# Task order at two places of a decoder step: later gates a column group ahead, gate sigmoid and first scores earlier

## The edit

In the later list, the gates of column group c+1 come before the branches of group c, so that four gates run before the first branch. In the projection list, two of three turns of key rows (`k_rows` 6 and 7) move ahead of the two `hidden` tasks of the compression. ScalarE takes the sigmoid of the sparse gates while TensorE computes `hidden` 0; VectorE waits for it only at the first sparse pair. TensorE starts its first four score products when ScalarE's projection tasks and `cmp_v` 0 are emptied, and waits for all of them after these.

```diff
--- before.py
+++ after.py
@@ -128,8 +128,9 @@
     t += [("dil_k", c) for c in range(6)]
     t += [("k_rows", c) for c in range(6)]
     t += [("nsa_q", c) for c in range(4)]
+    t += [("k_rows", c) for c in range(6, 8)]
     t += [("hidden", kv) for kv in range(2)]
-    t += [("k_rows", c) for c in range(6, 9)]
+    t += [("k_rows", 8)]
     t += [("cmp_k_T", 0), ("cmp_v", 0), ("cmp_v", 1)]
     return t
 
@@ -306,9 +307,11 @@
 def later_tasks():
 
     t = []
+    t += [("gate", (0, b)) for b in (1, 2)]
     for c in range(KC):
-        for b in (1, 2):
-            t += [("gate", (c, b)), ("branch", (c, b))]
+        if c + 1 < KC:
+            t += [("gate", (c + 1, b)) for b in (1, 2)]
+        t += [("branch", (c, b)) for b in (1, 2)]
     for x, i in enumerate(TILE_ORDER):
         t += [("mix", i)]
         if x:
@@ -1114,7 +1117,8 @@
                 mm.then_inc(filled, 1)
 
 
-            proj_all_emptied(pe)
+            pe.wait_ge(act_emptied, p_act)
+            proj_emptied(pe, "cmp_v", 0)
 
             def pair_scores(v, first, end):
 
@@ -1309,6 +1313,7 @@
                 mm.then_inc(early_filled, 1)
 
             pair_scores(0, 0, 4)
+            proj_all_emptied(pe)
             for step in range(N_PAIRS + 1):
                 if step < N_PAIRS:
                     pair_scores(step, 4, 6)
@@ -1589,7 +1594,8 @@
             for n, (kind, a) in enumerate(proj):
                 if not p_owner[n][0]:
                     continue
-                act.wait_ge(filled, n + 1)
+                if (kind, a) != ("hidden", 0):
+                    act.wait_ge(filled, n + 1)
                 if kind == "x_T":
                     i, h = a
                     m = token_rows(i)
@@ -1617,7 +1623,14 @@
                     last = nc.scalar.copy(halves(kT[:, a]), pair(n)[:, :, 0:HALF])
                 elif kind == "hidden":
                     if a == 0:
+                        for i in range(NT):
+                            proj_emptied(act, "rows", (0, i))
+                        nc.scalar.activation(nsa_gate[:, 0:QT, :], vtok[:, 0:QT, GATES:VW], ACT.Sigmoid)
+                        nc.scalar.activation(nsa_gate[0:NS, QT, :].rearrange("p (h b) -> p b h", b=3),
+                                             vtok[0:NS, QT, GATES:VW].rearrange("p (b h) -> p b h", b=3),
+                                             ACT.Sigmoid).then_inc(gates_ready, 1)
                         act.wait_ge(dve_emptied, p_owner[at["conv_b", 3]][1])
+                        act.wait_ge(filled, n + 1)
                     for g in range(2):
                         c0 = (NCMP + 1) * g
                         b = gelu_b[:, 2 * a + g:2 * a + g + 1]
@@ -1628,11 +1641,6 @@
 
 
             proj_all_emptied(act)
-
-            nc.scalar.activation(nsa_gate[:, 0:QT, :], vtok[:, 0:QT, GATES:VW], ACT.Sigmoid)
-            nc.scalar.activation(nsa_gate[0:NS, QT, :].rearrange("p (h b) -> p b h", b=3),
-                                 vtok[0:NS, QT, GATES:VW].rearrange("p (b h) -> p b h", b=3),
-                                 ACT.Sigmoid).then_inc(gates_ready, 1)
 
             def joint_exponential(v, r):
                 top, total, spare = pair_stat[v % 2]
@@ -2076,11 +2084,11 @@
                         last = v.tensor_copy(ynsaT[rows, :, c0:c0 + 16].rearrange("p j (n t) -> p j n t", n=2), got[:, g])
                 last.then_inc(dve_turned, 1)
 
-            dve.wait_ge(gates_ready, 1)
             dve.wait_ge(dil_tables_in, 48)
             dve.wait_ge(u_out, 32)
             for step in range(N_PAIRS + 1):
                 if step == N_DIL:
+                    dve.wait_ge(gates_ready, 1)
                     dve.wait_ge(nsa_tables_in, 16)
                 apart = step > N_DIL
                 if step < N_PAIRS:
```

## The computation

```python
z = x @ w_in                       # one projection, its columns split among mixers and gates
y_conv = short_conv(z)             # A
y_dil = dilated_attention(z)       # B: three head groups, softmax over their joint scores
y_nsa = sum(sigmoid(g_b) * attention_b(z) for b in (compressed, selected, window))   # C
# the compressed keys and values are gelu(blocks @ w1) @ w2 over 32-row blocks of rows
def merge_branches(parts, y_conv, y_dil, y_nsa, w_bc, w_bd, w_bn, w_o):
    g = sigmoid(parts['merge_gate']).reshape(..., 3, 1024)
    m = g[0] * (y_conv @ w_bc) + g[1] * (y_dil @ w_bd) + g[2] * (y_nsa @ w_bn)
    return m @ w_o
x = layer_norm(ALPHA * x + mix)
x = layer_norm(ALPHA * x + moe(x) + sigmoid(x @ ple_gate) * (p @ ple_proj))
```

## Baseline

| | us |
|---|---|
| median of 3 runs | 1323.15 (1321.58 to 1326.84) |
| profiled execution, its own time | 1324.31 |
| its span in the trace | 1322.6 |
| TensorE busy (PE) | 1264.3 (96%) |
| VectorE busy (DVE) | 339.0 (26%) |
| ScalarE busy (ACT) | 228.4 (17%) |
| chain that ended last | PE 86%, DMA 6%, DVE 4% |

### Profiler output for the unedited kernel

The page is one execution under the profiler, slowest core; times in us unless marked ns, Lnnn a source line. Parts: engine busy times, 40 slices in busy tenths (PEclk is TensorE's granted clock), DMA queues, the critical chain, the costliest instruction groups (busy, mean ns, idle before and its releaser), DMA issues.

```text
span 1322.6 us, 16002 instructions
## 1 busy us (share of the span) xinstructions
PE 1264.3 (96%) x6395; PEld 777.9 (59%) x6395; DVE 339.0 (26%) x1001; ACT 228.4 (17%) x550; POOL 103.7 (8%) x170
## 2 busy tenths in 40 slices
PE   7999999999989999999989999999998999999976
PEld 5777667778766667766667777444544443323322
DVE  2130002201176873222111111445311110202106
ACT  1001000000167883424100000001001010000002
POOL 1000001002040003030000000000310000000011
PEclk8999999999989999999999999999999999999998
DMA  9973233441312006554360300810559999999954
GB/s 274 123 144 70 86 118 111 127 117 42 103 69 63 1 2 200 155 178 128 93 197 0 127 1 0 297 73 17 171 188 356 326 324 366 378 358 396 398 222 166
DMA packets 127713, 217.13 MB, mean 164 GB/s; under 512 B 19360, under 2 KB 67424, under 8 KB 127477
## 3 DMA queue, kind: packets, MB, share of 16 engines
q1 hardware_dynamic: 113750, 179.78, 40.4%
q0 software_dynamic: 13888, 36.31, 10.9%
HBM read 192.28 MB, written 22.17 MB: 162 GB/s over the span
## 4 chain that ended last, share of the span: by engine, by line
PE 86%; DMA 6%; DVE 4%; SPq 2%; issue 1%; ACT 1%; POOL 0%; DVEq 0%; POOLq 0%; ACTq 0%
PE ps L1003 31%; PE ps L1449 11%; PE ps L630 10%; PE ps L1307 7%; PE ps L1458 5%; PE ps L1057 5%; PE ps L1137 3%; PE ps L1172 3%; PE ps L1148 3%; DMA arena<-expert_w_down_dram 2%; PE ps L1094 1%; DMA arena<-w_branch_nsa_dram 1%; PE ps L1242 1%; DMA arena<-c_pick_dram 1%; DMA arena<-c_neg_dram 1%
## 5 line engine op out<-in xcount | busy, mean ns | idle before, releaser
L1003 PE MATMUL ps<-arena 128*128 128x288 f32 x1696 | 417.1, 409 | 5.4 <-DMA arena<-w_branch_nsa_dram 4.6
L1003 PEld LDWEIGHTS ps<-arena 128*128 128x128 f32 x1696 | 323.3, 191 | 96.7 <-DMA arena<-w_branch_nsa_dram 5.1
L1449 PE MATMUL ps<-arena 128*32 128x512 f32 (+2 forms) x896 | 168.9, 595 | 1.8 <-DVE arena L2293 1.8
L630 PE MATMUL ps<-arena 128*128 128x512 f32 (+3 forms) x456 | 150.8, 542 | 1.9 <-DVE arena L2255 1.7
L1449 PEld LDWEIGHTS ps<-arena 128*32 128x32 f32 (+2 forms) x896 | 58.7, 130 | 108.2 <-issue 108.1
L630 PEld LDWEIGHTS ps<-arena 128*128 128x128 f32 (+1 forms) x456 | 66.9, 172 | 81.5 <-issue 80.2
L1307 PE MATMUL ps<-arena 128*128 128x288 f32 x384 | 99.0, 408 | 0.0
L1458 PE MATMUL ps<-arena 128*32 128x512 f32 (+2 forms) x448 | 87.6, 612 | 4.0 <-DMA arena<-expert_w_down_dram 3.7
L1307 PEld LDWEIGHTS ps<-arena 128*128 128x128 f32 x384 | 70.5, 190 | 20.0 <-issue 2.8
L1057 PE MATMUL ps<-arena 128*128 128x384 f32 (+1 forms) x192 | 63.9, 494 | 0.0
L1458 PEld LDWEIGHTS ps<-arena 128*32 128x32 f32 (+2 forms) x448 | 29.7, 132 | 54.7 <-issue 51.5
(11 more groups left out here) (266 smaller groups left out, 854.6 us busy)
## 6 DMA issues: line engine op xcount, KB each, us to landing
arena<-expert_w_gate_dram SPq DMA_DIRECT2D x16, 2048.0 KB, 12.9
arena<-expert_w_up_dram SPq DMA_DIRECT2D x16, 2048.0 KB, 14.2
arena<-expert_w_down_dram SPq DMA_DIRECT2D x16, 2048.0 KB, 14.2
arena<-w_in_dram SPq DMA_DIRECT2D x7, 1536.0 KB, 7.5
arena<-w_in_dram SPq DMA_DIRECT2D x10, 1024.0 KB, 12.2
y_d<-arena POOLq DMA_DIRECT2D x12, 512.0 KB, 7.9
arena<-x_prompt_dram SPq DMA_DIRECT2D x8, 512.0 KB, 8.9
arena<-w_in_dram SPq DMA_DIRECT2D x2, 2048.0 KB, 36.4
```

Source lines behind the costliest of these rows:

```text
L630: return lambda k: nc.tensor.matmul(product_rows(n, i, h)[:, 0:w], lhs(k)[:, i * P:i * P + m], rhs(k, h), start=(k == 0), stop=(k == chunk ...
L1003: mm = nc.tensor.matmul(bank(n, b)[:, 0:HALF], lhs(k), rhs[:, k, b * HALF:(b + 1) * HALF], start=(k == 0), stop=(k == chunks - 1))
L1449: mm = nc.tensor.matmul(ps[rows, up_bank(p, j), :], xgT[p % 3][:, k, rows], matrix(r, j)[:, k, :], start=(k == 0), stop=(k == KC - 1))
```

## Timing with the edit

Change in run time: -0.51%.

The changed kernel took 1319.63 us (median, 1314.85 to 1323.04), the kernel before 1324.54 us (1321.58 to 1326.84) in the same comparison. The ratio is 0.9949 with a 95% interval of 0.9935 to 0.9963: faster by 4.9 to 8.6 us.

The account below looks back on a forecast made before the run. TensorE was taken to bound both places, the chain of waits running through it apart from short gaps. The terms -4.6 - 1.7 + 0.4 - 1.8 gave -7.7 us, to 1315.5 us, range 1311.5 to 1320.5.

Parts of the forecast that it names:

- faster by over 0.5%: Whole kernel: the case that its time falls by more than 0.5%, chance 0.56.
- within 0.5%: Whole kernel: the case that its time stays within 0.5% of the kernel before, chance 0.40.
- The wait, 4.6 us: Between first gate and first branch: TensorE's 4.63 us standstill for branch weights goes, covered by the second gate's 8.03 us.
- the clock behind it, 1.7 us: After the gates' gap: granted clock of 0.59 for 3.6 us and 0.97 for 8 us costs 1.7 us, which should go.
- The longer loop over the sigmoid buffers: Gate stage: about 2.4 us for sum and sigmoid, hidden behind a 4.0 us sparse branch; costs 0.4 us once, at the end.
- The scores, 1.8 us: Start of the scores: VectorE's and TensorE's waits go, key rows give back some 0.2 us; gain 1.8 us on the path.
- VectorE's wait: Start of the scores: VectorE's 2.02 us between last copy and next work, held by the sigmoid, goes.
- the moved key rows: Where TensorE waits for the gelu: key rows leaving that place give back some 0.2 us of the scores' gain.
- the code behind: After the changed stages: transfers there are triggered by work done and move along, with no term of their own.

## Review

### Why the prediction was right

The forecast was a fall of 7.7 us to 1315.5 us, in a range of 1311.5 to 1320.5 us; measured were 1319.63 us, in the upper part of the range, and a ratio of 0.9949 (0.9935 to 0.9963), which is 4.9 to 8.6 us. The ratio forecast, 0.9942, lies inside. The interval has 0.5% inside it, so the measurement does not decide between "faster by over 0.5%" (given 0.56) and "within 0.5%" (given 0.40). Of the 4.1 us by which the median lies above the forecast, 1.4 us are the base: the kernel before took 1324.54 us beside it and not 1323.15 us. The other 2.7 us are not traced to a stretch.

**Main cause.** TensorE used to stand still for 4.63 us between the first gate and the first branch, until the branch weights had landed, and then ran at a lower clock. With the second gate in between it does neither: the stage from the first gate to the last sum fell from 178.40 to 172.52 us, and was 172.52 us in all three profiles with the new order of the gates. With that one gate moved and all others left in place, the stage took 171.82 us and the whole kernel 0.9940 (0.9914 to 0.9965) of the time before. With the new order of the gates alone it took 172.52 us, and the kernel 0.9926 (0.9906 to 0.9947), in another comparison than the 0.9949 of the whole change; so the ratios do not show that the part at the scores adds to the gates' gain.

**The wait, 4.6 us, and the clock behind it, 1.7 us.** The forecast was that both go once the second gate covers the landing, and both did. Nine products that only fill the wait, which itself stays, brought the granted clock behind it from 0.59 to 1.00 and the stage down by 1.86 us to 176.54 us, 1.69 us of it behind the wait. The transfers ran at 348 GB/s in both, so it is the idle time that costs the clock. That the size of 1.7 us fits so well is in part because it was read from the very profile that it is compared with: with the wait left in and only the scores moved, the clock behind it was 0.50 for 4 us and 0.76 for another 4 us, and cost 3.0 us. The Trainium skill, in "TensorE: Matmul & The Clock Gate", section "Part 1: The HAM clock gate", says that the array runs at 1.2 or 2.4 GHz according to how busy it has been; the trace agrees, with 0.50 (1.2 GHz) behind the idle time and 1.00 (2.4 GHz) where it was filled.

**The longer loop over the sigmoid buffers.** With the gates ahead, a gate's sigmoid must wait until VectorE's sum has freed its buffer. The forecast was that this hides behind the sparse branch and costs 0.4 us once, at the end. The trace has one wait of 0.44 us there and none before. So the lead of all other gates only cost: the stage with one gate moved was 0.70 us shorter than with all moved.

**The scores, 1.8 us.** The forecast was 2.0 us for VectorE's wait, less 0.2 us for the moved key rows. The size was nearly right: from the last copy of the projection to the first gate it took 286.11 us, and 286.01 us with only this part of the change, against 287.75 us in the mean of four profiles with the old order, which lie up to 1.1 us apart. That is 1.6 to 1.7 us, less 0.23 us that the key rows cost ahead of that copy. Only this part gave a ratio of 0.9975 (0.9959 to 0.9990).

The way there was not as told, and that the size came out is in part luck. VectorE begins 1.88 us earlier after its last copy, but the table of the exponential, which used to load beside the first scores, now loads behind the first maximum for 1.28 us, a cost that the forecast left out. So the first exponential is only 0.45 us earlier. Part of the rest came from VectorE's first scaling, which took 2.13 us beside GpSimd's clearing of memory (1.95 us in the three other profiles with the old order) and 1.26 us now. Counted from the last copy the scaling starts earlier than before (5.93 and 6.71 us after it), but the clearing has moved further, from 6.58 to 4.47 us: in the kernel's text it waits for the key rows to be written out, and GpSimd now issues the last of these transfers 0.90 us ahead of that copy, where it was 0.87 us behind it. With the table loaded early the exponential came 1.28 us sooner, the scaling met the clearing again and took 2.14 us, and the stretch gained 0.40 us. So the late load costs little only because it keeps the two apart. The Trainium skill, in "GPSIMD Engine Reference", section "8. Key points", says that GpSimd shares its SBUF interfaces with VectorE, with contention for some of VectorE's instructions; the trace agrees in the durations, 0.75 us alone and 2.14 us beside the clearing. No run took the clearing itself away. On the mean of the profiles, 1.2 of the 1.7 us are gained by the end of that scaling; the remaining 0.5 us lie in unchanged code behind it and are not traced. TensorE's clock may have a part in both: it was 0.57 in the first scores of the kernel before and 1.00 in those of the changed one.

**What else moves the total.** The forecast took the code behind as fixed. From the last sum to the combining products seven profiles have 455.99 to 462.52 us, in the same code. That spread is as large as the gain, so one profile's span cannot be set against another's; the stretches and the timed ratios can. In the two profiles compared here, 3.36 us lost ahead of the changed code and 2.28 us gained behind it partly cancel, by chance. The spread is not explained in full.

### What to carry to other kernels

Where an engine waits for a transfer that can't be issued earlier, count the work that is ready and doesn't need it, and move just enough of it ahead to cover the landing: here one gate of 8 us, moved alone, gained all that a new order of all sixteen gates did. Price the wait with the clock behind it, from the windows after the gap, and expect that price to vary: 1.7 and 3.0 us here. When a wait is taken off a path, look for what ran hidden beside it, such as a table load, for it may now stand on the path, and look at what the work on the path meets on other engines once it has moved.

### What the runs showed of the hardware

TensorE's clock falls unevenly behind the same pause. The 32 products of the router come behind a pause of 2.8 us in all seven kernels, in code that none of them changes. In the timelines of before and after:

```profile
911.16 3.84 PE L1387 MATMUL ps<-arena 128*32 128x288 f32 x32 [2.84 <-DVE arena L2275]
```

```profile
906.64 2.15 PE L1392 MATMUL ps<-arena 128*32 128x288 f32 x32 [2.84 <-DVE arena L2283]
```

The five other profiles have 2.15, 3.33, 3.61, 3.72 and 3.83 us. In the windows the granted clock there is 0.57 before and 1.00 after. So up to 1.7 us of a difference between two profiles can come from one short pause that neither kernel changed.
